# An eighth pair of buffers for split weights, where the last pair of raw buffers was

## The chip, the cores and the metric

The kernel runs on the eight cores of one Trainium2 chip. Each core runs the same program on its own inputs, and no core waits for another. The metric is the device time of the slowest core in microseconds (us). A core has TensorE (PE; PEld is its weight load), VectorE (DVE), ScalarE (ACT), GpSimd (POOL), SyncE (SP), which here issues nearly all transfers, and 16 DMA engines.

## The reference, cut to what matters

Two layers work on 512 tokens of width 1024 in float32. Each layer is a half-step feed-forward block, a mixer, and a second half-step feed-forward block. The first mixer is a differential attention (queries, keys and values of four heads) beside a pool over trailing windows; the second is a short convolution between two gates.

```
x = x + 1/2 * SwiGLU(RMSNorm(x))                   # 1024 -> 2816 -> 1024, four times in all
x = x + W_o[ DiffAttn(heads) || MultiScalePool ]   # layer 0: W_in is 1024 x 2048, W_o is 1024 x 1024
x = x + W_out( B * conv3( C * h ) )                # layer 1: W_in is 1024 x 3072, W_out is 1024 x 1024
```

Every weight is read once by every core: 320 units of 512 KB.

## The kernel before

**Tokens and stages.** A core owns 64 tokens. The first feed-forward block, the keys and the values are computed for all 512 tokens on every core (lines L546 to L548 and L553 to L555 with `gx`); from the attention's scores on a core works on its own tokens and two neighbours (66 rows; L553 to L555 with `ys`, `gs`, `hs`), and in the last feed-forward block on 64 tokens (L570, L571).

**The weight stream.** The weights lie in HBM as 320 units, u = 0 to 319, in the order of use. A unit is 128 partitions of 1024 float32 numbers. From unit 4 on SP loads them in pairs: pair p holds units 2p and 2p+1, one transfer of 1 MB (L456, `load_pair`). The stretches of units are: first feed-forward block 0 to 65, keys 66 to 69, queries 70 to 73, values 74 to 77, pool input 78 to 81, mixer's output 82 to 89 (U_EVEN_OUT = 82), second block 90 to 155, third 156 to 221, second mixer 222 to 253, last block 254 to 319.

**Raw and split buffers.** A pair lands in a pair of raw buffers. ACT then copies a unit into the first half of a split buffer, rounded to the matmul's float type (L944, `whi` or `split_more`), and DVE writes the rest, raw minus rounded, to its second half (L1277, `wlo` or `split_more`). PE uses both halves, three products for each block. Nine units (the set WHOLE: 82, 83, 255, 257, 258, 263, 271, 279, 287) are not split; PE reads them from the raw buffer (L541). A raw pair is free again when DVE has split both its units, or when PE has used a whole one. A split buffer is free when PE has used its unit.

**Where they lie.** Ten raw pairs (`raw`, 20 units) and four split pairs (`whi`, `wlo`) stand from the start. When the first part is over, 64 KB a partition that held `gx`, `values`, `probs`, `qk_tok`, `qk_square`, `qT` and `h` become five more raw pairs (`raw_more`, 40 KB) and three more split pairs (`split_more`, 24 KB). The raw pairs over `gx` open as the values' units are used. The fifth lies over `values` and opens when the attention has weighed the values of all four heads (`o_ps` at 4). The split pairs lie over `probs` (one) and over the queries' and keys' tiles (two).

**The order in which they are used.** `raw_slots` writes the ring of raw pairs out by hand from pair 49 on: 15 places, so that pair p takes the place of pair p - 15 once all are in use. SP issues in the order of the stream: a pair whose place is not free holds up all behind it. Pair 55 waits for PE's use of units 82 and 83, pair 56 for the split of units 84 and 85, pair 57 for 86 and 87, pair 58 for the attention (`o_ps`), pair 59 for the split of units 88 and 89, pair 60 for 90 and 91, pair 61 for 92 and 93. `split_slots` does the same for the split pairs: unit u takes the place of the split unit seven before it.

**Who splits when.** ACT and DVE call `ahead(used, before)` at fixed points of their programs, between their other work. It splits all units whose split buffer was last used by a unit below `used`, and no unit at or above `before`. For most of the second part DVE goes through `lead(end)`, that is `ahead(end - LAG, end + LEAD)` with LAG = 2 and LEAD = 3. ACT has no upper bound there. In the last block DVE gives the upper bound alone and waits for ACT's copy.

```
            def lead(end):
                ahead(end - LAG, end + LEAD)
```

The functions that the change touches follow, with what calls them.

Of the kernel before, what the change touches and what calls it, by code (L numbers as in the profile page):

```python
# [37 lines left out]
HEADS = 4  # L38
# [18 lines left out]
PAD = 5 * UNIT // 16  # L57
RAW = 20
GX_SLOTS = 8
X_SLOTS = 2  # L60
EXTRA = GX_SLOTS + X_SLOTS
SPLIT = 4
MORE_SPLIT = 3
LAG = 2
LEAD = 3
PAIR_LEAD = 5
# [8 lines left out]
U_V = U_Q + 4  # L75
U_U = U_V + 4
U_EVEN_OUT = U_U + 4
# [9 lines left out]
FFN_GU = 2 * NB * FF // UNIT  # L87
FFN_DOWN = FFN_UNITS - FFN_GU
FIRST_EXTRA = U_U + RAW
BEFORE_X = 10  # L90
FIRST_MORE = U_EVEN_OUT + 4
MORE_OVER_H = 2

# [121 lines left out]
def raw_slots():  # L215

    first_extra, pairs = FIRST_EXTRA // 2, RAW // 2
    ring = []
    for i in range(0, GX_SLOTS // 2, 2):
        ring += [pairs + i, pairs + i + 1, i // 2]  # L220
    ring += list(range(GX_SLOTS // 4, BEFORE_X // 2)) + [pairs + GX_SLOTS // 2] + list(range(BEFORE_X // 2, pairs))
    slots, uses, before = [], [], []
    last, count = {}, {}
    for p in range(UNITS // 2):
        slot = p % pairs if p < first_extra else ring[(p - first_extra) % len(ring)]
        if p >= first_extra and slot < pairs:
            slot = (slot + first_extra) % pairs
        for i in range(2):
            slots.append(2 * slot + i)
            uses.append(count.get(slot, 0))  # L230
            before.append(last[slot] + i if slot in last else None)
        count[slot] = count.get(slot, 0) + 1
        last[slot] = 2 * p
    return slots, uses, before


def split_slots():
# [3 lines left out]
    for u in range(UNITS):  # L241
# [3 lines left out]
        else:  # L245
            if u < FIRST_MORE:
                slot = count % SPLIT
            else:
                first = count if first is None else first
                at = (count - first) % (SPLIT + MORE_SPLIT)  # L250
                slot = SPLIT + MORE_SPLIT - 1 - at if at < MORE_SPLIT else (first + at - MORE_SPLIT) % SPLIT
            slots.append(slot)
# [6 lines left out]

def build(nc, x_in, stream, params, w_pool, lambdas, mask_in, windows_in, ident_in, pairs_in, halo_in, out):  # L260
    raw_slot, raw_use, slot_before = raw_slots()
    split_slot, split_before, split_count = split_slots()

    with ExitStack() as ctx:
        def sb(name, shape, dt=F32):
            return ctx.enter_context(nc.sbuf_tensor(name, shape, dt))

        def sem(name):
            return ctx.enter_context(nc.semaphore(name))


        with ExitStack() as later:
            def second_part(name, shape, dt=F32):
                return later.enter_context(nc.sbuf_tensor(name, shape, dt))

            raw_more = second_part("raw_more", [P, EXTRA, UNIT])
            split_more = second_part("split_more", [P, MORE_SPLIT, 2, UNIT], F32R)
        gx = sb("gx", [P, NB, 2, T], F32R)
# [48 lines left out]
        pairs = sb("pairs", [P, OWN])  # L327
# [21 lines left out]

        raw_in = [sem(f"raw_in{i}") for i in range(RAW + EXTRA)]  # L350
        x_in_done = [sem(f"x_in{i}") for i in range(len(X_BLOCKS) - 1)]
# [29 lines left out]
        def landed(u):  # L381

            slot = raw_slot[u]
            return raw_in[slot if u < len(FIRST_KS) else slot - slot % 2], 16 * (raw_use[u] + 1)

        def raw_unit(u):
            slot = raw_slot[u]
            return raw[:, slot, :] if slot < RAW else raw_more[:, slot - RAW, :]

        def split_unit(u):  # L390

            slot = split_slot[u]
            if slot < SPLIT:
                return whi[:, slot, :], wlo[:, slot, :]
            return split_more[:, slot - SPLIT, 0, :], split_more[:, slot - SPLIT, 1, :]

        def splittable(u, used):

            return u < UNITS and (split_before[u] is None or split_before[u] < used)
# [15 lines left out]
        def up_end(f, c):  # L415

            return U_FFN[f] + sum(2 * NB * width // UNIT for _, width in CHUNKS[:c + 1])
# [20 lines left out]
        @block.sync  # L438
        def _(sp):
            def load(u):  # L440
                sp.dma_start(raw_unit(u), stream[u // 2, :, u % 2 * UNIT:(u % 2 + 1) * UNIT]).then_inc(raw_in[raw_slot[u]], 16)

            def load_pair(u):
                for before in slot_before[u:u + 2]:
                    if before in WHOLE:
                        sp.wait_ge(w_used, before + 1)
                    elif before is not None:
                        sp.wait_ge(lo_done, split_count[before])
                slot = raw_slot[u]
                if slot_before[u] is None and slot >= RAW:  # L450
                    if slot < RAW + GX_SLOTS:
                        sp.wait_ge(w_used, U_V + (slot - RAW) // 2 + 1)
                    else:
                        sp.wait_ge(o_ps, HEADS)
                both = raw[:, slot:slot + 2, :] if slot < RAW else raw_more[:, slot - RAW:slot - RAW + 2, :]
                sp.dma_start(both.rearrange("p a n -> p (a n)"), stream[u // 2, :, 0:2 * UNIT]).then_inc(raw_in[slot], 16)  # L456

            def x_blocks(i):
                own = slice(X_BLOCKS[i], X_BLOCKS[i + 1])
                sp.dma_start(x[:, own, :], x_in[:, own, :]).then_inc(x_in_done[i], 16)  # L460

            sp.dma_start(raw_unit(0)[:, 0:CHUNK], stream[0, :, 0:CHUNK]).then_inc(first_half, 16)
            x_blocks(0)
            sp.dma_start(raw_unit(0)[:, CHUNK:], stream[0, :, CHUNK:UNIT]).then_inc(raw_in[raw_slot[0]], 16)
            x_blocks(1)
            for u in range(1, len(FIRST_KS)):
                load(u)
                x_blocks(u + 1)
            for dst, src in ((lam_rows[:, :, :], lambdas), (ident[:, :], ident_in), (mask, mask_in),
                             (windows, windows_in), (pool_w[:, :, :], w_pool), (halo[:, :], halo_in),  # L470
                             (pairs[:, :], pairs_in[:, 0:OWN]), (repeat[:, :], pairs_in[0:OWN, OWN:])):
                sp.dma_start(dst, src).then_inc(consts_in, 16)
            for u in range(len(FIRST_KS), UNITS, 2):
                load_pair(u)
            for n in range(HALVES):
                sp.wait_ge(tok_new, 2 * 4 + n + 1)
                sp.dma_start(out[:, n * CHUNK:(n + 1) * CHUNK],
                             x_tok[0:OWN, n * CHUNK:(n + 1) * CHUNK]).then_inc(stored, 16)
            sp.wait_ge(stored, 16 * HALVES)
# [451 lines left out]
        def _(act):  # L931
            rounded = [0]

            def ahead(used, before=UNITS):

                while rounded[0] < before and splittable(rounded[0], used):
                    u = rounded[0]
                    rounded[0] += 1
                    if u in WHOLE:
                        continue  # L940
                    act.wait_ge(*landed(u))
                    if split_before[u] is not None:
                        act.wait_ge(w_used, split_before[u] + 1)
                    act.activation(split_unit(u)[0], raw_unit(u), ACT.Copy).then_inc(hi_done, 1)  # L944
# [115 lines left out]
            def take_heads(i):  # L1060

                part = slice(i * PAIR_HEADS * P, (i + 1) * PAIR_HEADS * P)
                act.wait_ge(o_ps, (i + 1) * PAIR_HEADS)
                act.activation(act_tok[0:ROWS, 0, part], ps[0:ROWS, O_BANKS[i], part], ACT.Copy)
                act.activation(square_tok[0:ROWS, 0, part], ps[0:ROWS, O_BANKS[i], part],
                               ACT.Square).then_inc(o_squared, 1)

            def round_heads(i):
                act.wait_ge(oT_ps, i + 1)
                act.activation(ys[:, i * PAIR_HEADS:(i + 1) * PAIR_HEADS, 0, :],  # L1070
                               ps[:, OT_BANKS[i], i * PAIR_HEADS * ROWS:(i + 1) * PAIR_HEADS * ROWS]
                               .rearrange("p (a n) -> p a n", n=ROWS), ACT.Copy, scale=sub_gain[:, 0:1]).then_inc(y_hi, 1)
# [33 lines left out]
            take_weights(3)  # L1106
            round_heads(0)
            take_heads(1)
            ahead(U_EVEN_OUT, FIRST_MORE + 3)
            round_heads(1)  # L1110


# [571 lines left out]
```

## Time and profile before

| | |
|---|---|
| median of three runs (lowest, highest) | 791.08 us (789.74, 791.44) |
| the profiled execution | 788.03 us |
| its span on the slowest core, core 5 | 785.8 us |
| spans of the eight cores | 781.1 to 785.8 us |
| busy on core 5: PE, DVE, ACT, POOL | 98%, 68%, 53%, 6% |
| DMA queue of SP | 170.82 MB, 63.5% of 16 engines' span |

The profile is of one execution and its slowest core. A matmul's end is modelled, so a PE that is shown as busy can still be waiting for nothing in particular. The page gives the share of the 16 DMA engines that is busy, and the GB/s moved, for 40 slices of the span; a slice is 19.6 us. What an instruction waited for is inferred from semaphores.

### The profile page before, as it was taken

The page shows a single profiled execution, that of the slowest core. Times are in us where ns is not written, and L with a number is a line of the kernel's source. Part 1 is how long each engine was busy: PE and PEld are TensorE (multiplying, and loading weights), DVE is VectorE, ACT ScalarE, POOL GpSimd, SP SyncE. Part 2 cuts the span into 40 slices and gives each one's busy share as a digit, 9 for nine tenths or more (in the row PEclk, how much of TensorE's full clock was granted, in tenths as well). Part 3 has the DMA queues.
Part 4 walks back from the last instruction along what each step waited for, and adds up shares of the span by engine and source line. Part 5 has one row for each costly group of instructions (what it writes and reads, how often), then busy time and mean ns, then how long its engine had stood idle before and what let it go on. Part 6 is the DMA issues. An engine that isn't in the chain of part 4 may idle for free.

```text
span 785.8 us, 9175 instructions; the slowest of 8 cores (781.1 to 785.8 us)
## 1 busy us (share of the span) xinstructions
PE 768.8 (98%) x3520; PEld 565.5 (72%) x3520; DVE 535.1 (68%) x608; ACT 418.0 (53%) x529; POOL 49.9 (6%) x52
## 2 busy tenths in 40 slices
PE   7999999999999999999999989999999999999997
PEld 6888888888888888888876546575566755647784
DVE  4465444454444544455666788998988989978888
ACT  5442322323223232234484678877777777857895
POOL 2400000000000000002350020000100001000000
PEclk8999999999999999999999999999999999999999
DMA  8992233231232313321356399999999999999995
GB/s 247 341 336 90 94 108 108 73 125 71 107 108 79 126 64 108 107 87 75 112 192 232 118 322 342 348 347 344 326 344 343 344 335 333 345 346 344 327 347 184
DMA packets 25440, 171.46 MB, mean 218 GB/s; under 512 B 3231, under 2 KB 3570, under 8 KB 5172
## 3 DMA queue, kind: packets, MB, share of 16 engines
q1 hardware_dynamic: 25252, 170.82, 63.5%
q8 instruction: 28, 0.46, 0.3%
q14 instruction: 16, 0.13, 0.1%
q10 hardware_dynamic: 144, 0.04, 0.0%
HBM read 170.59 MB, written 0.26 MB: 217 GB/s over the span
## 4 chain that ended last, share of the span: by engine, by line
PE 80%; DVE 10%; DMA 6%; ACT 2%; issue 1%; POOL 0%; SPq 0%; DVEq 0%; ACTq 0%; POOLq 0%
PE ps L546 15%; PE ps L548 15%; PE ps L547 15%; PE ps L553 10%; PE ps L554 10%; PE ps L555 10%; DMA raw<-stream 4%; DVE wlo L1277 3%; DVE split_more L1277 3%; PE ps L570 1%; PE ps L541 1%; DMA x<-x_in 1%; PE ps L571 1%; DVE gx L1285 1%; PE ps L847 1%
## 5 line engine op out<-in xcount | busy, mean ns | idle before, releaser
L944 ACT ACTIVATE whi<-raw 128x1024 fp32r<-128x1024 f32 x171 | 176.5, 1056 | 244.2 <-PE ps L548 227.1
L1277 DVE TENSOR_TENSOR wlo<-raw,whi 128x1024 fp32r<-128x1024 f32 x171 | 207.3, 1237 | 19.4 <-ACT whi L944 19.4
L546 PE MATMUL ps<-gx,whi 128*128 128x512 f32 x348 | 137.3, 395 | 3.7 <-DVE gx L1285 3.7
L547 PE MATMUL ps<-gx,whi 128*128 128x512 f32 x348 | 136.4, 392 | 0.0
L548 PE MATMUL ps<-gx,wlo 128*128 128x512 f32 x348 | 136.4, 392 | 0.0
L546 PEld LDWEIGHTS ps<-gx,whi 128*128 128x128 f32 x348 | 66.0, 190 | 18.3 <-issue 4.7
L1277 DVE TENSOR_TENSOR split_more<-raw,split_more 128x1024 fp32r<-128x1024 f32 x65 | 77.0, 1215 | 0.2
L547 PEld LDWEIGHTS ps<-gx,whi 128*128 128x128 f32 x348 | 66.1, 190 | 13.9 <-issue 0.2
L548 PEld LDWEIGHTS ps<-gx,wlo 128*128 128x128 f32 x348 | 65.9, 189 | 14.0
L944 ACT ACTIVATE split_more<-raw 128x1024 fp32r<-128x1024 f32 x65 | 66.4, 1051 | 4.4 <-PE ps L555 2.4
L546 PE MATMUL ps<-h,whi 128*128 128x512 f32 x176 | 68.5, 389 | 0.0
L547 PE MATMUL ps<-h,whi 128*128 128x512 f32 x176 | 68.5, 389 | 0.0
L548 PE MATMUL ps<-h,wlo 128*128 128x512 f32 x176 | 68.5, 389 | 0.0
L1350 DVE SCALAR_TENSOR_TENSOR x<-ps,x 128x512 f32<-128x512 f32 x56 | 38.5, 690 | 36.7 <-PE ps L548 36.7
L1331 DVE TENSOR_TENSOR ubuf<-ps,R 128x512 f32<-128x512 f32 x22 | 15.2, 690 | 68.5 <-PE ps L548 68.5
L553 PE MATMUL ps<-whi,gs 128*66 128x512 f32 (+1 forms) x140 | 53.1, 379 | 0.8 <-DVE gs L1485 0.6
L554 PE MATMUL ps<-wlo,gs 128*66 128x512 f32 (+1 forms) x140 | 52.9, 378 | 0.0
L555 PE MATMUL ps<-whi,gs 128*66 128x512 f32 (+1 forms) x140 | 52.9, 378 | 0.0
L1277 DVE TENSOR_TENSOR wlo<-raw_more,whi 128x1024 fp32r<-128x1024 f32 x40 | 47.5, 1216 | 1.4 <-ACT whi L944 1.2
L496 POOL TENSOR_TENSOR acc<-acc,squares 128x512 f32<-128x512 f32 x16 | 21.5, 1343 | 353.2 <-ACT squares L1001 335.9
L944 ACT ACTIVATE whi<-raw_more 128x1024 fp32r<-128x1024 f32 x40 | 41.3, 1053 | 3.8 <-PE ps L555 2.1
L1326 DVE TENSOR_TENSOR gbuf<-ps,R 128x512 f32<-128x512 f32 x22 | 15.2, 691 | 38.8 <-PE ps L548 38.8
(220 smaller groups left out, 1229.4 us busy)
## 6 DMA issues: line engine op xcount, KB each, us to landing
raw<-stream SPq DMA_DIRECT2D x119, 1024.0 KB, 16.1
raw_more<-stream SPq DMA_DIRECT2D x39, 1024.0 KB, 22.2
raw<-stream SPq DMA_DIRECT2D x3, 512.0 KB, 11.1
x<-x_in SPq DMA_DIRECT2D x3, 512.0 KB, 11.8
raw<-stream SPq DMA_DIRECT2D x2, 256.0 KB, 3.9
x<-x_in SPq DMA_DIRECT2D x2, 256.0 KB, 4.4
pool_w<-w_pool SPq DMA_DIRECT2D x1, 256.0 KB
out<-x_tok SPq DMA_DIRECT2D x2, 128.0 KB, 2.3
```

Source lines behind the costliest of these rows:

```text
L496: pool.tensor_tensor(acc[:, :], acc[:, :], squares[:, m % 2, :], ALU.add).then_inc(sq_added, 1)
L546: pe.matmul(dst, hi, moving_hi, start=begin, stop=False)
L547: pe.matmul(dst, hi, moving_lo, start=False, stop=False)
L548: return pe.matmul(dst, lo, moving_hi, start=False, stop=end)
L553: pe.matmul(dst, tokens_hi, hi, start=begin, stop=False)
L554: pe.matmul(dst, tokens_hi, lo, start=False, stop=False)
L555: return pe.matmul(dst, tokens_lo, hi, start=False, stop=end)
L944: act.activation(split_unit(u)[0], raw_unit(u), ACT.Copy).then_inc(hi_done, 1)
L1277: dve.tensor_tensor(lo, raw_unit(u), hi, ALU.subtract).then_inc(lo_done, 1)
L1326: dve.tensor_tensor(gbuf[:, :], ps[:, bank, :], R[:, :], ALU.mult).then_inc(gate_scaled, 1)
L1331: dve.tensor_tensor(ubuf[:, :], ps[:, bank + 1, :], R[:, :], ALU.mult).then_inc(up_scaled, 1)
L1350: dve.scalar_tensor_tensor(x[:, m, :], ps[:, DOWN_BANKS[(NB * q + m) % len(DOWN_BANKS)], :], 0.5, x[:, m, :], ALU.mult, ALU.add).then_inc( ...
```

## The change

The fifth pair of `raw_more`, over `values`, goes. `raw_more` shrinks from ten units to eight (32 KB) and `split_more` grows from three pairs to four (32 KB), in the same 64 KB, so the split pair that is new lies over `values`. The ring of raw pairs has 14 places, and pair 58 takes the place of pair 44 (units 88 and 89) in place of the pair over `values`; from there on pair p waits for pair p - 14, so pair 58 waits for what pair 59 waited for, and so on. Unit u takes the split buffer of the split unit eight before it. ACT copies one unit more, unit 89, ahead of `round_heads(1)`, behind its wait for `o_ps`.

```diff
 GX_SLOTS = 8
-X_SLOTS = 2
-EXTRA = GX_SLOTS + X_SLOTS
+EXTRA = GX_SLOTS
 SPLIT = 4
-MORE_SPLIT = 3
+MORE_SPLIT = 4
...
-BEFORE_X = 10
...
-    ring += list(range(GX_SLOTS // 4, BEFORE_X // 2)) + [pairs + GX_SLOTS // 2] + list(range(BEFORE_X // 2, pairs))
+    ring += list(range(GX_SLOTS // 4, pairs))
...
                 if slot_before[u] is None and slot >= RAW:
-                    if slot < RAW + GX_SLOTS:
-                        sp.wait_ge(w_used, U_V + (slot - RAW) // 2 + 1)
-                    else:
-                        sp.wait_ge(o_ps, HEADS)
+                    sp.wait_ge(w_used, U_V + (slot - RAW) // 2 + 1)
...
             take_heads(1)
-            ahead(U_EVEN_OUT, FIRST_MORE + 3)
+            ahead(U_EVEN_OUT, FIRST_MORE + MORE_SPLIT)
             round_heads(1)
```

## Rows read from the trace of the kernel before

**Rows 1.** The page's busy share of the DMA engines in 40 slices.
```profile
DMA  8992233231232313321356399999999999999995
```

**Rows 2.** Stretches of core 5: busy us (count) by engine, clock, DMA share, GB/s.
```profile
444.00:448.00 4.00, 3.74 (x13) 1.41 (x14) 3.33 (x8) 3.07 (x7) 0.82 (x1) 1.00 0.00 0
448.00:450.00 2.00, 1.88 (x13) 1.05 (x12) 1.14 (x3) 0.39 (x1) 0.97 (x2) 1.00 0.05 4
450.00:451.00 1.00, 0.88 (x9) 0.64 (x7) 0.91 (x2) 0.49 (x2) 0.00 (x0) 1.00 0.68 82
451.00:452.00 1.00, 1.00 (x5) 0.63 (x6) 0.42 (x1) 1.00 (x3) 0.00 (x0) 1.00 0.70 213
452.00:456.00 4.00, 3.15 (x16) 1.88 (x15) 1.92 (x4) 2.38 (x4) 0.88 (x2) 1.00 1.02 350
456.00:460.00 4.00, 2.90 (x17) 1.60 (x16) 4.00 (x5) 3.37 (x6) 0.00 (x0) 1.00 0.98 324
460.00:464.00 4.00, 3.37 (x15) 1.81 (x14) 3.35 (x5) 2.64 (x6) 0.01 (x1) 1.00 1.00 322
464.00:468.00 4.00, 3.55 (x20) 1.94 (x17) 3.43 (x6) 2.88 (x4) 3.33 (x3) 1.00 1.00 303
500.00:600.00 100.00, 99.86 (x482) 61.97 (x481) 89.21 (x90) 77.04 (x91) 3.36 (x3) 1.00 0.99 341
774.00:777.00 3.00, 2.46 (x9) 1.47 (x10) 2.87 (x4) 2.07 (x4) 0.00 (x0) 1.00 0.36 153
```

**Rows 3.** Chain that ended last, its last pieces: start us, length us, what.
```profile
743.96 32.98 DMA raw<-stream
...
776.96 1.07 ACT split_more L944
...
778.06 0.98 DVE split_more L1277
```

**Rows 4.** Timeline of SP, core 5: issues of pairs 55, 58, 59, 60 and 61.
```profile
447.99 0.33 SPq L456 DMA_DIRECT2D raw<-stream  x1
...
451.10 0.56 SPq L456 DMA_DIRECT2D raw_more<-stream  x1
...
457.20 0.33 SPq L456 DMA_DIRECT2D raw<-stream  x1
...
460.06 0.33 SPq L456 DMA_DIRECT2D raw<-stream  x1
...
464.35 0.33 SPq L456 DMA_DIRECT2D raw<-stream  x1
```

**Rows 5.** DMA issues at 451.10 and 457.20, core 5: KB each, us to landing.
```profile
raw_more<-stream SPq DMA_DIRECT2D x1, 1024.0 KB, 14.0
...
raw<-stream SPq DMA_DIRECT2D x1, 1024.0 KB, 11.4
```

**Rows 6.** Timeline of DVE: unit 88, then 89 and 90.
```profile
454.77 1.21 DVE L1277 TENSOR_TENSOR split_more<-raw,split_more 128x1024 fp32r<-128x1024 f32 x1
455.91 2.35 DVE L1277 TENSOR_TENSOR wlo<-raw,whi 128x1024 fp32r<-128x1024 f32 x2
```

**Rows 7.** Timeline of ACT around `round_heads(1)` (L1070); idle before it in brackets.
```profile
451.43 1.05 ACT L944 ACTIVATE split_more<-raw 128x1024 fp32r<-128x1024 f32 x1
454.10 0.37 ACT L1070 ACTIVATE ys<-ps,sub_gain 128x132 fp32r<-128x132 f32 x1 [1.62 <-PE ps L875]
```

**Rows 8.** Core 4, issues of pairs 59 (with its us to landing) and 61; span.
```profile
454.12 0.33 SPq L456 DMA_DIRECT2D raw<-stream  x1
...
raw<-stream SPq DMA_DIRECT2D x1, 1024.0 KB, 8.6
...
461.27 0.33 SPq L456 DMA_DIRECT2D raw<-stream  x1
...
core 4: 781.9 us, clock 1.000
```

**Rows 9.** DVE's waits from 456 to 786: us in total, times, longest.
```profile
DVE wlo L1277 <- ACT whi L944: 2.8, 5, 0.7
```

## Prediction

> **What bounds the kernel now.** I read the page's DMA strip first. The DMA engines are full in the first three slices, one to three tenths busy from the 4th to the 20th, and three to six tenths in the next three; from the 24th, which begins at 452 us, they are full to the end but for the last slice [rows 1]. PE is shown 98% busy over the whole span, but that cannot decide here, since a matmul that waits for weights can be drawn as busy; so I looked for the stretch in which data ends last.
>
> The table of stretches shows how the full time begins. From 444 to 448 us nothing is moved, up to 450 next to nothing, then the engines fill within two microseconds, and from 452 on they are 98 to 102% busy at 303 to 350 GB/s; in the long stretch from 500 to 600 us it is 341 GB/s at 0.99 [rows 2]. The stream ends at 777: in the last three microseconds the share is 0.36. The chain that ended last says the same from the other end: its piece before the tail is the last transfer, 743.96 to 776.94, ACT's copy of the unit starts 0.02 us after the landing, and then come two splits, the last products and sums and the store [rows 3]. From the landing to the span's end it is 785.8 - 776.94 = 8.9 us.
>
> That one transfer shows 32.98 us. It is queueing: from 448 us on the pairs 55 to 159 are moved, 105 of them, and the last lands at 776.94, so a pair takes (776.94 - 450) / 105 = 3.1 us, and 33 us are about ten pairs that were issued ahead of it. So the end is set by three things alone: when the stream starts after its pause, whether it runs dry later, and the 8.9 us behind its last landing. Each microsecond of idle DMA engines after 450 us would move the end by a microsecond; a faster PE, ACT or DVE moves nothing.
>
> **What starts the stream.** Pair 55 waits for PE's use of two whole units and is issued at 447.99 [rows 4]. Pairs 56 and 57 follow it before pair 58, whose place in the ring comes behind theirs. Pair 58 waits for the attention and goes out at 451.10. Pair 59 waits for unit 89: DVE splits 88 from 454.77 and 89 and 90 from 455.91 in 2.35 us for both, so 89 is done at 457.1 [rows 6], and the issue is at 457.20 [rows 4].
>
> **The change, part by part.**
>
> *The start.* Pairs 55 to 57 keep their places and their waits: 0.
>
> *Unit 89's copy on ACT.* It comes behind unit 88's copy, which ends at 452.48, and ahead of `round_heads(1)`, before which ACT sat idle for 1.62 us [rows 7]. A copy takes 1.05 us, so it fits with half a microsecond to spare: 0. Without that cover it would delay `round_heads(1)`, the rest of the heads and PE's next unit by up to 1.05 us. DVE then splits 88, 89 and 90 back to back as before [rows 6], so 89 is not done earlier than 457.1.
>
> *The order on DVE.* With seven split buffers the lower condition of `lead(end)` lets DVE take units up to end + 4, with eight up to end + 5, but its bound is end + 2 in both. DVE's list of work is the same, save for one unit more at a turn, which it would have taken next anyway. In the last block DVE goes by its own bound and waits for ACT's copy: from 456 us on such waits are 2.8 us in all, five of them [rows 9]. So the eighth pair lets ACT run further ahead of a DVE that does not follow, and DVE is what frees raw buffers.
>
> *The issues.* From pair 58 on each pair waits for what the next one waited for, and since DVE is not earlier, it goes out when the next one did: pair 58 at 457.20 in place of 451.10, pair 59 at 460.06, pair 60 at 464.35 [rows 4]. Behind the waiting issue on SP's queue stands only the stream itself. Six microseconds later for pair 58 cost something only if the engines have run out of pairs 55 to 57 by then.
>
> *Whether they run out.* Bytes by the table: 8 + 82 + 213 = 303 KB by 452, 4 x 350 more by 456 (1,703), 4 x 324 by 460 (2,999), 4 x 322 by 464 (4,287), 4 x 303 by 468 (5,499) [rows 2]. A pair is 1,049 KB. From an issue to its packets: pair 55's issue at 447.99 shows nearly nothing until 450 and full engines only after 451, so 2 us for the first engine and about 3 for the last.
> - Pair 58: three pairs, 3,146 KB, are through at 460 + 147 / 322 = 460.5. Its packets come at 459.2 to 460.2. Covered.
> - Pair 59: four pairs, 4,194 KB, are through at 463.7; its packets come at 462.1 to 463.1. Covered.
> - Pair 60: five pairs, 5,243 KB, are through at 464 + 956 / 303 = 467.15; its packets come at 466.35 to 467.35. The last engines are up to 0.2 us late.
> - Behind it the queue grows again, since DVE frees a pair faster than 3.1 us while PE works on what is stored (2.35 us for two units back to back [rows 6]). Even before, the pairs of 451.10 and 457.20 waited 14.0 and 11.4 us for their landing, against the 3.1 us that one takes in the stream [rows 5].
>
> So on core 5 I take +0.1 us, between 0 and 0.2. The bound above is a core whose stream is quicker. On core 4 pair 59 lands at 454.12 + 8.6 = 462.7, and what would release pair 60 there is the issue of 461.27, whose packets come at 463.3 to 464.3: 0.6 to 1.6 us dry [rows 8]. But that core's span is 781.9 us, 3.9 below core 5's, so it would still end ahead. The core that ends last is likely one whose stream is slow, and its engines do not run dry. I keep 0 and +1.6 us as ends.
>
> *The late part.* With 14 raw pairs instead of 15 the queue ahead of the last transfer is about nine pairs instead of ten: 0. Behind the landing ACT starts at once and DVE right after it [rows 3], so neither waits for a free split buffer, and the 8.9 us stay: 0.
>
> Sum: 788.03 + 0.1 = 788.1 us for the profiled execution. That execution is 3.05 us below the median of the runs, so I forecast 791.08 + 0.1 = 791.2 us.
>
> **A rule beside it.** The stream's long stretch runs at 341 GB/s [rows 2], and the sum above takes a dry microsecond as lost. The Trainium skill (HBM Reference, Specifications (TRN2)) has two neighbouring cores share one memory, some 358 GB/s each, with about 425 for a core that streams alone. By that rule what a quick core leaves in a dry moment goes to its neighbour, and the sum would be 0 or a little under instead of +0.1; no row here shows two neighbours trading. It changes neither sign nor class.
>
> **The rivals.**
>
> *The stream runs dry at its restart (slower).* Place: 457 to 468 us, pairs 58 to 60 behind units 89, 91 and 93. Core 4's rows speak for it: 0.6 to 1.6 us [rows 8]. Against it: core 5's bytes, which last until the next packets come. It decides where the first three pairs are through before about 459.2 to 460.2 us on the core that ends last, which needs (3,146 - 303) / 8.2 to / 7.2 = 347 to 395 GB/s from 452 on, against 324 to 350 here [rows 2]. If two such gaps of the larger size came in a row on the last core, +3.2 us; the middle of the case is +2, so 793.1 us. The Trainium skill (Perfetto Trace Analysis, Optimization Strategy) says that gaps on the engine that should be saturated can mean too few buffers. By it a raw pair should not be taken from the DMA engines; the pause of 444 to 450 us bears that out for the place, and no gap behind it does.
>
> *The last transfer's issue sets the end (slower).* Read literally, the chain makes 33 us of one transfer that starts when its buffer comes free at 743.96 [rows 3]. Pair 159 now takes the place of pair 145 instead of 144, one pair later, 3.1 us: 794.2 us. Against it stands the strip, full from 452 on [rows 1]: an issue that is later finds a queue that is one shorter.
>
> *The splits set the end (faster).* If PE's and DVE's work, and not the stream, decided the late part, an earlier copy would take away DVE's waits for ACT, 2.8 us at most [rows 9]: 788.3 us. Against it: the last copy begins 0.02 us after the landing [rows 3], so nothing of ACT or DVE is late at the end.
>
> That the change does nothing is inside the forecast: DVE's bound keeps the eighth pair from being used for more than ACT's lead.
>
> **How the numbers follow.** About 0.2%, 1.6 us, is what a measurement of this kernel can tell from no change; the three runs span 1.7 us. The forecast (a full stream with the same start) gets 0.79. The dry restart gets 0.11, since core 4 shows that it can happen but not on the core that counts. The literal chain gets 0.03. The splits as the bound get 0.07. So faster 0.07, same 0.79, slower 0.14. The forecast's own range is the spread of the runs around 791.2, with the 1.6 us of the bound above in part: 789.7 to 792.2. Going to the middle of the dry restart above and a little under the fastest run below leaves less than 2 in 10 out: 789.3 to 793.1.
>
> **What would show it.** Right: the DMA share stays near 1.00 in each stretch from 452 to 774 us; pair 58 is issued near 457.2 and pair 60 near 464.3; transfers of that time take some 3 us less from issue to landing than the 11.4 to 14.0 us of before; the last landing is near 777 and the tail 8.9 us; ACT's copy of unit 89 stands at 452.4 with `round_heads(1)` still at 454.1. Wrong: stretches between 459 and 470 with a share well under 1 on the slowest core, or a last landing that moves by over 1.6 us, or a last copy that starts later than its landing. A start of the stream other than 448 us would overturn the sum at its root: all of it rests on that start being untouched.

## The result, and the profile after

The kernel after takes 792.57 us (median of 20 runs), the kernel before 790.85 us (20 runs on the same chip). Over the runs that compare, the ratio is 1.0015 [1.0008, 1.0022]: 0.0015 x 790.85 = 1.2 us slower, between 0.6 and 1.7. On another chip the same two kernels gave 1.0007 [0.9998, 1.0015], 0.55 us, not clear of zero. The forecast was 791.2 us, +0.1 us against its base; the class "within 0.2%" came out, near its slow edge. 792.57 us lies above the forecast's own range of 789.7 to 792.2 and inside the wider one of 789.3 to 793.1. Executions in which the chip granted some cores a mean clock below 0.97 are left out of every ratio, and four of the runs below met no others.

The profiled execution of after took 792.93 us, with spans of 786.1 to 791.1 us; the slowest core is 6. The page's strip of the DMA engines looks like that of [rows 1]:

```profile
DMA  8993233232333323231567499999999999999994
```

The strip is too coarse for the question. The stretches of core 6 (columns as in [rows 2]) show the restart:

```profile
448.00:450.00 2.00, 1.88 (x12) 1.01 (x11) 1.14 (x3) 0.39 (x1) 1.26 (x2) 1.00 0.39 66
450.00:451.00 1.00, 1.00 (x10) 0.89 (x10) 1.00 (x2) 0.37 (x1) 0.00 (x0) 1.00 1.00 328
452.00:456.00 4.00, 3.15 (x16) 1.88 (x15) 1.90 (x4) 3.32 (x5) 0.88 (x2) 1.00 0.99 328
456.00:460.00 4.00, 2.91 (x16) 1.64 (x15) 4.00 (x5) 3.37 (x6) 0.00 (x0) 1.00 0.98 287
460.00:464.00 4.00, 3.35 (x15) 1.79 (x14) 3.35 (x6) 2.65 (x4) 0.00 (x0) 1.00 0.96 297
464.00:468.00 4.00, 3.77 (x20) 2.07 (x18) 3.44 (x5) 2.87 (x6) 3.35 (x3) 1.00 0.99 311
468.00:472.00 4.00, 3.75 (x16) 2.25 (x17) 4.00 (x5) 3.98 (x5) 0.00 (x0) 1.00 0.96 305
500.00:600.00 100.00, 99.86 (x481) 61.99 (x480) 89.23 (x90) 77.01 (x91) 3.36 (x3) 1.00 0.99 338
```

On this core almost nothing is lost: the share stays at 0.96 to 0.99. Its stream starts faster than core 5's of [rows 2]: full from 450 us, where that one showed 0.68 up to 451 and 0.70 up to 452.

The issues on SP's queue, core 6 (L451 is L456 of before; pairs 55, 58, 59 and 60):

```profile
448.28 0.33 SPq L451 DMA_DIRECT2D raw<-stream  x1
...
457.49 0.33 SPq L451 DMA_DIRECT2D raw<-stream  x1
...
460.36 0.33 SPq L451 DMA_DIRECT2D raw<-stream  x1
...
464.65 0.33 SPq L451 DMA_DIRECT2D raw<-stream  x1
```

Pairs 58, 59 and 60 go out 9.2, 12.1 and 16.4 us behind pair 55, which are exactly the distances of pairs 59, 60 and 61 in [rows 4]. Each is issued when the next one was. Their times to the landing (KB, us; pairs 58 and 59) fall from the 14.0 and 11.4 us of [rows 5]:

```profile
raw<-stream SPq DMA_DIRECT2D x1, 1024.0 KB, 7.3
...
raw<-stream SPq DMA_DIRECT2D x1, 1024.0 KB, 7.5
```

A transfer that waits less behind others is not a faster one: it says that the queue has shrunk. When pairs 58 to 61 are issued, three earlier pairs have not landed on core 5 of before, and two on core 6 of after.

ACT and DVE, core 6, answer to [rows 6, 7]:

```profile
451.71 2.00 ACT L939 ACTIVATE split_more<-raw 128x1024 fp32r<-128x1024 f32 x2
...
454.39 0.37 ACT L1065 ACTIVATE ys<-ps,sub_gain 128x132 fp32r<-128x132 f32 x1 [0.68 <-PE ps L870]
...
455.07 2.35 DVE L1272 TENSOR_TENSOR split_more<-raw,split_more 128x1024 fp32r<-128x1024 f32 x2
```

Unit 89's copy, the second of the two at 451.71, fills the gap (ACT's idle time falls from 1.62 to 0.68 us), and `round_heads(1)` starts 6.1 us behind pair 55's issue, as before (454.10 - 447.99). The end of the chain:

```profile
749.06 33.14 DMA raw<-stream
782.20 0.02 issue
782.22 1.07 ACT split_more L939
...
783.32 0.98 DVE split_more L1272
```

It is [rows 3] again, and the tail is 791.1 - 782.20 = 8.9 us.

So where is the time? Not on core 6's restart, but on cores whose stream starts ahead of their neighbour's. Core 1 of after (pair 55 issued at 445.15):

```profile
448.00:450.00 2.00, 1.88 (x9) 1.15 (x9) 0.49 (x2) 1.96 (x4) 0.69 (x2) 1.00 1.02 422
452.00:454.00 2.00, 1.92 (x9) 1.16 (x10) 2.00 (x3) 2.00 (x3) 0.00 (x0) 1.00 1.08 373
454.00:456.00 2.00, 1.07 (x5) 0.39 (x3) 2.00 (x4) 1.42 (x2) 0.00 (x0) 1.00 0.41 135
```

Core 0 of the same trace:

```profile
448.00:450.00 2.00, 1.88 (x14) 1.25 (x12) 1.60 (x3) 0.37 (x1) 0.37 (x1) 1.00 0.17 49
454.00:456.00 2.00, 1.77 (x8) 1.10 (x9) 2.00 (x3) 2.00 (x3) 0.00 (x0) 1.00 0.96 266
456.00:458.00 2.00, 1.24 (x6) 0.46 (x4) 2.00 (x3) 1.58 (x2) 0.00 (x0) 1.00 0.98 401
```

While core 0 moves 49 GB/s from 448 to 450 us, core 1 runs at 422. (Each core's times count from its own first instruction, and no row shows how far two cores' zeros lie apart; that such stretches coincide is read from rates that move against each other.) The last of its engines ends pair 57 at 456.2, most of them sooner, and pair 58, issued only at 454.36, is not there to follow: the engines are 0.41 busy. [Rows 8] showed a core of that kind, core 4, whose pair 58 was out in time.

### The profile page after: what moved, and what is told of

It reads as the page before. It is cut to its first block, busy times and chain, and to the rows that moved or that the text cites. A ratio compares the mean times of both kernels' runs of the same rounds, so it can differ in the third digit from the quotient of the medians.

```text
span 791.1 us, 9175 instructions; the slowest of 8 cores (786.1 to 791.1 us)
## 1 busy us (share of the span) xinstructions
PE 772.3 (98%) x3520; PEld 568.8 (72%) x3520; DVE 534.5 (68%) x608; ACT 418.6 (53%) x529; POOL 50.0 (6%) x52
## 4 chain that ended last, share of the span: by engine, by line
PE 75%; DVE 11%; DMA 9%; ACT 2%; issue 1%; POOL 0%; SPq 0%; DVEq 0%; ACTq 0%; POOLq 0%
PE ps L541 15%; PE ps L542 15%; PE ps L543 15%; PE ps L548 10%; PE ps L549 10%; PE ps L550 10%; DMA raw<-stream 8%; DVE wlo L1272 3%; DVE split_more L1272 3%; DMA x<-x_in 1%; DVE gx L1280 1%; ACT gx L993 1%; DVE x L1345 1%; ACT split_more L939 0%; PE ps L807 0%
## 5 line engine op out<-in xcount | busy, mean ns | idle before, releaser
L939 ACT ACTIVATE whi<-raw 128x1024 fp32r<-128x1024 f32 x166 | 172.3, 1056 | 252.7 <-PE ps L543 225.5
L1272 DVE TENSOR_TENSOR wlo<-raw,whi 128x1024 fp32r<-128x1024 f32 x166 | 201.6, 1240 | 21.0 <-ACT whi L939 21.0
L1272 DVE TENSOR_TENSOR split_more<-raw,split_more 128x1024 fp32r<-128x1024 f32 x80 | 94.5, 1216 | 0.3 <-ACT split_more L939 0.2
L939 ACT ACTIVATE split_more<-raw 128x1024 fp32r<-128x1024 f32 x80 | 80.9, 1051 | 7.0 <-DMA raw<-stream 5.1
L548 PE MATMUL ps<-whi,gs 128*66 128x512 f32 (+1 forms) x128 | 47.8, 373 | 0.8 <-DVE gs L1480 0.7
L549 PE MATMUL ps<-wlo,gs 128*66 128x512 f32 (+1 forms) x128 | 47.7, 373 | 0.0
L550 PE MATMUL ps<-whi,gs 128*66 128x512 f32 (+1 forms) x128 | 47.7, 372 | 0.0
L548 PE MATMUL ps<-split_more,gs 128*66 128x512 f32 (+1 forms) x112 | 43.5, 388 | 0.6 <-DVE gs L1480 0.5
L549 PE MATMUL ps<-split_more,gs 128*66 128x512 f32 (+1 forms) x112 | 43.2, 386 | 0.0
L550 PE MATMUL ps<-split_more,gs 128*66 128x512 f32 (+1 forms) x112 | 43.2, 386 | 0.0
```

The source lines that it names most:

```text
L548: pe.matmul(dst, tokens_hi, hi, start=begin, stop=False)
L549: pe.matmul(dst, tokens_hi, lo, start=False, stop=False)
L550: return pe.matmul(dst, tokens_lo, hi, start=False, stop=end)
L1272: dve.tensor_tensor(lo, raw_unit(u), hi, ALU.subtract).then_inc(lo_done, 1)
```

## The experiments

Three theories. **Stream**: the end is set by when the stream starts, how long it runs dry behind that, and its rate; the change costs what it makes dry. **Depth**: one raw pair less lowers the stream's rate throughout. **Splits**: ACT and DVE set the end, and earlier copies help. All kernels stand against before on the same chip: 787.99 us for runs 1 to 4, 787.62 us on another chip for runs 5 to 8.

**1. Before, unchanged: the measure of the comparison.**

> The kernel before, unchanged, once more, as the measure of what a run alone can differ by and for a second trace. Three theories are on the table for the measured +0.15%. Stream: the end is set by when the transfers start after their pause near 444 us and by how long the DMA engines then run dry; the change lets them run dry a little at the restart. Depth: a queue that is one pair shorter lowers the rate of the whole stream (the trace after shows 337 to 338 GB/s in every stretch, the one of before 340 to 346). Splits: the work on ACT and DVE sets the end. All expect 1.000 within 0.1% here. Stream expects that this trace too may show 337 to 339 GB/s, the rate being a matter of the execution; depth expects 340 to 346 again.

788.46 us, 1.000 [0.999, 1.001].

**2. Pair 58 and the eight behind it wait for the pair two places later.** Before, with SP's wait added for pairs 58 to 66:

```diff
+                if 58 <= u // 2 < 67:
+                    for other in (u - 26, u - 25):
+                        ...  # its split, or PE's use of a whole unit
```

> The kernel before, with pairs 58 to 66 held back on SP until the units of the pair 13 before are split (before: 15, changed kernel: 14). The suspected cost is doubled at the restart alone; behind pair 66 all 15 raw pairs are in use again. By the issue times and bytes of the first trace the engines should be dry for 2.2 us ahead of pair 58, 1.2 ahead of pair 59 and hardly behind that. Stream: +3.4 us, between +2.5 and +4.5 (ratio 1.003 to 1.006). Depth: +0 to +1, since the queue is as long as before for nine tenths of the stream. Splits: 0.

791.54 us, 1.0048 [1.0034, 1.0062]: +3.8 us where 3.4 were expected. Pairs 58 and 60 go out 12.1 and 18.7 us behind pair 55. The stretches of its core 1 show what that leaves:

```profile
456.00:460.00 4.00, 3.27 (x17) 1.88 (x18) 3.35 (x5) 2.90 (x5) 0.00 (x0) 1.00 0.32 107
460.00:464.00 4.00, 4.00 (x22) 2.48 (x21) 3.96 (x5) 2.63 (x5) 2.81 (x2) 1.00 0.73 256
```

Buffers, splits and late queue are as before, so dry time at the restart alone moves the end, nearly one for one: 4.45 us dry in the mean over the cores against 0.17, and the mean span of the eight cores over the compared executions goes from 783.4 to 787.6 us.

**3. Before, with the ring places of pairs 55 and 56 exchanged.** Pair 55 then waits for the splits of units 84 and 85, which come earlier, and pair 56 for PE's use of units 82 and 83.

```diff
-    ring += list(range(GX_SLOTS // 4, BEFORE_X // 2)) + [pairs + GX_SLOTS // 2] + ...
+    ring += [3, 2, 4] + [pairs + GX_SLOTS // 2] + ...
```

> The kernel before with two places of the ring exchanged: pair 55 takes the place of pair 42 (units 84 and 85, split at 443.9 us) and pair 56 that of pair 41 (the whole units 82 and 83, used at 448), so the pause of the transfers ends 4.1 us earlier for one pair. Nothing else changes. Stream: one pair more is through by the time that pair 56 goes out, -3.1 us (between -2 and -4, ratio 0.995 to 0.9975). Depth: the same. Splits: 0, since no split or product comes earlier.

785.23 us, 0.997 [0.9958, 0.9981]: 2.4 us faster than before, and so faster than after too. Its core 1:

```profile
444.00:448.00 4.00, 4.00 (x16) 1.65 (x15) 3.35 (x7) 2.77 (x5) 1.45 (x2) 1.00 0.75 262
448.00:452.00 4.00, 3.76 (x22) 2.33 (x21) 2.24 (x4) 1.97 (x4) 0.91 (x3) 1.00 0.74 262
...
456.00:460.00 4.00, 2.91 (x16) 1.41 (x14) 3.61 (x5) 3.37 (x6) 0.00 (x0) 1.00 0.95 336
```

The stretch in which core 5 of before moved nothing [rows 2] is three quarters full. A gap of about a microsecond follows, from 448 to 452 us, before pair 56's packets come; behind it the engines stay nearly full, since pair 58 is out early. So the order of the places, with the same buffers, made part of the pause.

**4. After, with the same exchange** (`ring += [3, 2] + list(range(4, pairs))`).

> The changed kernel with the same exchange of two places. Pair 55 goes out near 443.9, but pair 58 still near 457.2, so pairs 55 to 57 are through some 3 us earlier and the engines wait for pair 58's packets, about 3 us dry. Stream: the gain of the exchange is lost again; against the kernel before +0 to +1.5 us (1.000 to 1.002), and 2 to 3 us above the exchange in the kernel before. Depth: the gain of 3.1 us stays and 1.2 us are lost as in the change, -1.9 us (0.9975). Splits: as the changed kernel, +1.2 us.

788.58 us, 1.0008 [0.9999, 1.0018]: none of the gain of the third run is left. Its core 2 starts as early (0.81 busy from 444 to 448 us), but then:

```profile
452.00:456.00 4.00, 2.99 (x12) 1.56 (x12) 4.00 (x5) 3.74 (x4) 0.00 (x0) 1.00 0.38 115
```

Pair 57 lands at 453.98 and pair 58 is issued at 454.68. The pair of buffers that the change takes is what would have bridged it: with it the exchange is worth 0.3%, without it nothing.

**5. After, unchanged, on the chip of runs 5 to 8.**

> The changed kernel once more, beside the kernel before on the same chip. Stream (the end is set by when the transfers start, by how long the engines run dry, and by the rate they find): +0.5 to +1.7 us (1.0006 to 1.0022), dry time of 0.5 to 1 us a core between 448 and 475 us against 0.2 before, and from 530 us on the 340 to 341 GB/s that the kernel before and its variants show on this chip; the 337 to 338 of the first trace of the changed kernel would then belong to the chip it ran on. Depth (a shorter queue lowers the rate throughout): 337 to 338 GB/s to the end here too.

788.27 us, 1.0007 [0.9998, 1.0015]. Its long stretch on core 0, and ahead of it that of the first run's core 3 (before):

```profile
500.00:600.00 100.00, 99.86 (x482) 61.97 (x481) 89.19 (x90) 77.03 (x91) 3.36 (x3) 1.00 1.00 341
```

```profile
500.00:600.00 100.00, 99.86 (x481) 62.13 (x480) 89.17 (x90) 77.93 (x91) 3.36 (x3) 1.00 1.00 341
```

Both 341 GB/s: the 338 of the profiled execution above does not come with the shorter queue. It may belong to that chip, on which before too takes 790.85 us, against 787.6 to 788.0 on the other two; no trace of before is known to be from there. That is against Depth.

**6. The order of issues alone.** Before, its buffers untouched, pairs 58 to 66 waiting for the units of pair p - 14 (the diff of run 2 with `u - 28`, `u - 27`).

> The kernel before, with pairs 58 to 66 held back on SP until the units of the pair 14 before are split, as in the changed kernel; all 15 raw pairs and seven split pairs stay, and from pair 67 on nothing is held back. Stream: the whole cost of the change is in these nine issues, +0.5 to +1.7 us as in the changed kernel (1.0006 to 1.0022). Depth: the queue is back to its length behind pair 66, so at most a fifth of the cost, 0 to +0.3 us (1.000).

788.37 us, 1.0004 [0.9995, 1.0013]; by the time of the slowest core this tells it neither from before nor from after. The spans of all eight cores do. Their mean over the compared executions on this chip is 783.1 us for before (31 executions), 784.6 for after (run 5, 11 executions) and 784.6 for this run (10): +1.5 us [1.2, 1.8] and +1.4 us [1.2, 1.7], with 95% intervals from resampling the executions. The nine issues alone cost what the change costs, and that is about the dry time: 1.42 us in this run's trace and 1.62 in run 5's, against 0.17 in run 1's. The loss is not even: from before to after the core that ends first goes from 780.8 to 783.1 us in the mean, the one that ends last from 785.6 to 786.2.

Its trace says the same: pairs 58 and 60 go out 9.2 and 16.4 us behind pair 55, the engines are 1.42 us dry, and core 2 shows after's gap:

```profile
460.00:464.00 4.00, 4.00 (x21) 2.40 (x20) 4.00 (x5) 2.65 (x5) 1.82 (x1) 1.00 0.93 328
464.00:468.00 4.00, 3.52 (x19) 1.95 (x18) 3.44 (x5) 2.88 (x5) 1.54 (x3) 1.00 0.67 219
```

The dry time thus comes from the wait; the new split pair is not needed for it.

**7. After, with units 88 and 89 split sooner.** They get the split buffers that are free first, ACT copies them earlier (its three changed calls of `ahead` are left out here), and DVE splits them ahead of its normalization of the heads.

```diff
-                slot = SPLIT + MORE_SPLIT - 1 - at if at < MORE_SPLIT else (first + at - MORE_SPLIT) % SPLIT
+                slot = (7, 6, first % SPLIT, (first + 1) % SPLIT, 5, 4, (first + 2) % SPLIT, (first + 3) % SPLIT)[at]
...
-            ahead(U_EVEN_OUT, FIRST_MORE + MORE_OVER_H)
+            ahead(U_EVEN_OUT, FIRST_MORE + MORE_OVER_H + 1)
             norm_heads(1)
+            ahead(U_EVEN_OUT, FIRST_MORE + MORE_OVER_H + 2)
             rest_of_heads(1)
```

> The changed kernel with units 88 and 89 in the split buffers 0 and 1, free since 438 us, and 90 and 91 over the attention's tiles; ACT copies 88 and 89 in its idle time near 447 and 449, DVE splits them ahead of norm_heads(1) and of rest_of_heads(1). Unit 89 is then done near 454.8 in place of 457.1, and pairs 58 to 60 go out 2.0 to 2.4 us earlier; the heads come up to 0.4 us later. Stream: the engines no longer run dry, so the cost of the change is gone: 0 us against the kernel before (0.999 to 1.001), 1.2 below the changed kernel. Depth: +1.2 us stays (1.0015).

788.46 us, 1.0007 [0.9997, 1.0018]: no better than after in time, a miss. Pair 58 goes out 1.6 us sooner on every core (7.6 instead of 9.2 us behind pair 55). Pair 60, which waits for unit 93, goes out 15.7 us behind pair 55 on six cores, 0.7 us sooner than in after, but 17.0 on cores 0 and 2. These two are also the ones that end last, at 785.8 and 786.0 us; the other six end at 784.3 at most. Core 0:

```profile
452.00:456.00 4.00, 2.42 (x10) 1.23 (x9) 2.95 (x4) 2.38 (x4) 0.63 (x1) 0.89 0.99 334
456.00:460.00 4.00, 4.00 (x17) 2.37 (x16) 2.25 (x3) 1.83 (x4) 0.00 (x0) 0.68 1.02 348
```

The granted clock fell to its lower level, 1.2 GHz, for 3.4 us in all on these two cores; in the traces of before and after it fell on no core between 22 and 750 us. On the other six pair 66 lands 41.1 us behind pair 55, as in before (41.3), and the mean span is 783.0 us. So in this trace the sooner splits win back the loss where the clock stays, and the two cores on which it falls set the end. No trace shows whether it was so in the other executions.

**8. Runs 7 and 4 together: sooner splits and the exchange.**

> The same, with the exchange of the places of pairs 55 and 56 as well (pair 55 goes out near 443.9). With pair 58 at 454.9 its packets come at 457 to 458, where pairs 55 to 57 are through at some 457. Stream: the exchange's gain, which the changed kernel alone lost, comes back: -2 to -3 us against the kernel before (0.9962 to 0.9975). Depth: -1.2 to -1.9 us.

788.36 us, 1.0004 [0.9993, 1.0015]; 2 to 3 us of gain were expected and did not come. Its core 1:

```profile
452.00:456.00 4.00, 2.42 (x10) 1.17 (x9) 2.96 (x4) 2.27 (x3) 0.50 (x1) 0.89 0.68 244
456.00:460.00 4.00, 4.00 (x17) 2.31 (x15) 2.25 (x3) 1.94 (x4) 0.00 (x0) 0.68 0.74 264
460.00:464.00 4.00, 3.88 (x17) 2.10 (x16) 3.74 (x5) 2.64 (x5) 0.74 (x1) 1.00 0.75 260
464.00:468.00 4.00, 3.54 (x19) 1.98 (x18) 3.44 (x5) 2.88 (x5) 2.61 (x3) 1.00 0.56 193
```

The gaps are not gone but spread, here over all four stretches: pair 58, out at 454.17, and pair 59, out at 458.58, are still too late for a stream that started 4 us sooner, and pair 60, out at 463.63, leaves the last gap. What is won at one late pair is waited for at the next. Cores 0 and 1 are again two on which the clock fell (0.89 and 0.68 above) and pair 60 was late, 17.0 us; but on the other six, where it goes out at 15.7, the engines are still 4.1 us dry in the mean.

**9 to 12. Depth in the late part, and a longer lead of DVE.** One kernel is before with pairs 112 to 159 waiting for the units of pair p - 11 (the diff of run 2 with 112, 160 and `u - 22`, `u - 21`); the other is run 8 with

```diff
-                ahead(end - LAG, end + LEAD)
+                ahead(end - LAG, end + (2 * LEAD if end <= U_FFN[0] else LEAD))
```

> The kernel before, with pairs 112 to 159 held back on SP until the units of the pair 11 before are split (before: 15), so that the queue is four pairs shorter in the last 150 us and untouched before that. By the issue and landing times of the first trace the queue still holds a pair or more at each issue. Stream (a queue that doesn't run dry costs nothing): 0 us, 1.000 within 0.1%. Depth (a shorter queue lowers the rate; one pair less for the whole stream was +1.2 us): some +2 us for four pairs over nearly half of it (1.0025).

> The changed kernel with the early splits of units 88 and 89 and the exchange of pairs 55 and 56, and with DVE's bound in the first turn raised from three units to six, so that units 91 to 93 are split ahead of the first sum of the turn and 94 and 95 a little earlier. The run without the raised bound gained nothing, and its trace has pair 60 go out as late as in the changed kernel, since unit 93 is split behind the second sum. Stream: with pair 60 some 4 us earlier the next late place is pair 61 or 62, 1 to 1.7 us dry, so of the exchange's 3.1 us some 1 to 2 come back: -1 to -2 us against the kernel before (0.9975 to 0.9987). If it is not that place: 0 to +0.5 us as without the raised bound.

Both ran twice; of the second time:

> The kernel before, with pairs 112 to 159 held back on SP until the units of the pair 11 before are split (before: 15), so that the queue is four pairs shorter in the last 150 us and untouched before that; once more, since the chip granted a lower clock in all executions of the first time. By the issue and landing times of the first trace the queue still holds a pair or more at each issue. Stream (a queue that doesn't run dry costs nothing): 0 us, 1.000 within 0.1%. Depth (a shorter queue lowers the rate; one pair less for the whole stream was +1.2 us): some +2 us for four pairs over nearly half of it (1.0025).

> The changed kernel with the early splits of units 88 and 89 and the exchange of pairs 55 and 56, and with DVE's bound in the first turn raised from three units to six, so that units 91 to 93 are split ahead of the first sum of the turn and 94 and 95 a little earlier; once more for the same reason. Stream: with pair 60 some 4 us earlier the next late place is pair 61 or 62, 1 to 1.7 us dry, so of the exchange's 3.1 us some 1 to 2 come back: -1 to -2 us against the kernel before (0.9975 to 0.9987). If pair 60 is not that place: 0 to +0.5 us as without the raised bound.

No ratio came of any of them. The two kernels took 859.9 and 866.1 us the first time, beside 859.6 of before, and 838.6 and 844.3 the second time, beside 840.5; nothing is read from these times. Whether four pairs less in the late part cost anything, and whether a longer lead closes the second gap, stays open.

The traces of the others side by side. Each number is a mean over the eight cores, counted from the issue of the pair that waits for units 82 and 83 (pair 55; 56 where the places are exchanged). "Dry" is idle time of the 16 DMA engines, from 3.5 to 30 us behind that issue, divided by 16; the last two columns are the time from pair 66's landing to the last one, and the tail.

| kernel | pair 58 out | pair 60 out | dry | pair 66 lands | to the last | tail |
|---|---|---|---|---|---|---|
| before (profiled) | 3.1 | 12.1 | 0.18 | 41.3 | 287.9 | 8.95 |
| before, run 1 | 3.1 | 12.1 | 0.17 | 41.4 | 287.7 | 8.94 |
| after (profiled) | 9.2 | 16.4 | 0.90 | 42.9 | 290.4 | 8.90 |
| after, run 5 | 9.2 | 16.4 | 1.62 | 42.2 | 288.3 | 8.92 |
| run 6 | 9.2 | 16.4 | 1.42 | 42.4 | 288.1 | 8.86 |
| run 2 | 12.1 | 18.7 | 4.45 | 45.3 | 288.4 | 8.86 |
| run 3 | 3.1 | 12.1 | 1.00 | 39.1 | 288.3 | 8.91 |
| run 4 | 9.2 | 16.4 | 4.16 | 42.5 | 287.7 | 8.87 |
| run 7 | 7.6 | 16.0 | 0.82 | 41.6 | 287.9 | 8.88 |
| run 8 | 7.6 | 16.0 | 4.39 | 41.8 | 288.0 | 8.88 |

Pair 60's 16.0 in runs 7 and 8 is a mean of two values, 15.7 and 17.0. Runs 1 to 8 agree within 0.7 us from pair 66 to the last and within 0.1 us in the tail. Whatever the edits do, they have done by then. Stream stands; Depth falls for one pair of fifteen; Splits has nothing to show: after's earlier copy gains nothing, run 2 moves the end with the splits' buffers untouched, and what run 7's sooner splits win on six cores goes with sooner issues, which is Stream.

## Why the prediction was nearly right, and which term was too small

**Start of the stream, 0: not touched by the edit, but not the constant it was taken for.** Pair 55 goes out between 444.4 and 448.0 us on the cores of before, and between 444.8 and 448.3 on those of after; the core that ends last is in both the one on which it goes out last. Runs 1 and 5 show 444.5 to 448.0 and 444.4 to 447.1. The traces show what sets it apart: the clock that TensorE was granted near 14 us. First core 5 of before, then its core 4, which issues pair 55 at 444.89:

```profile
12.00:16.00 4.00, 0.81 (x3) 0.68 (x3) 1.69 (x3) 2.40 (x4) 0.41 (x1) 0.76 1.01 367
16.00:20.00 4.00, 4.00 (x11) 3.12 (x10) 3.57 (x3) 3.20 (x5) 2.20 (x2) 0.50 0.99 276
```

```profile
12.00:16.00 4.00, 3.78 (x17) 2.85 (x16) 2.72 (x4) 3.60 (x5) 1.70 (x2) 1.00 0.96 304
```

Core 5 spends 6.8 us at the lower level, 1.2 GHz. In the four traces of before and after, the 20 cores without such a stretch issue pair 55 at 444.4 to 445.4 us, the eight with 3.4 us of it at 446.1 to 447.3, and the four with 6.8 us at 448.0 to 448.3. The 448 us on which the prediction rests are those of one such core.

**Copy of unit 89 and order on DVE, 0: right.** The copy ends before `round_heads(1)`, and DVE is not earlier. DVE's waits for ACT's copies into `whi`, core 6 from 456 to 786 us (in total, times, longest), are those of [rows 9] but for 0.6 us:

```profile
DVE wlo L1272 <- ACT whi L939: 2.2, 2, 1.8
```

DVE's waits for ACT's squares (`square_tok`) grew from 4.4 to 7.8 us in the same stretch, which the prediction did not look at; the last copy and the tail do not show it.

**The issues: right** to a tenth of a microsecond, as the distances above show.

**Dry time, +0.1 us: too small, and here the step failed.** The prediction has the sentence: "The core that ends last is likely one whose stream is slow, and its engines do not run dry." The bytes were counted at core 5's 303 to 350 GB/s [rows 2], a rate at which both neighbours stream and pair 55's packets come slowly. On after's core 6, whose neighbour, core 7, issues pair 55 within 0.2 us of it (448.08), that count holds: 0.38 us dry. It doesn't hold where one of two neighbours starts ahead. In run 5, core 1 starts ahead of core 0:

```profile
450.00:452.00 2.00, 1.15 (x7) 0.72 (x6) 1.04 (x2) 1.44 (x3) 0.00 (x0) 1.00 1.05 434
454.00:456.00 2.00, 0.90 (x8) 0.48 (x7) 2.00 (x3) 1.36 (x4) 0.00 (x0) 1.00 0.32 49
456.00:458.00 2.00, 1.37 (x7) 0.59 (x6) 1.35 (x4) 2.00 (x4) 0.00 (x0) 1.00 0.87 303
```

Core 0 of the same run, which is its slowest:

```profile
450.00:452.00 2.00, 2.00 (x10) 1.22 (x9) 0.59 (x2) 2.00 (x4) 0.88 (x2) 1.00 0.98 348
452.00:454.00 2.00, 1.15 (x8) 0.65 (x6) 0.98 (x3) 1.33 (x3) 0.00 (x0) 1.00 1.01 315
454.00:456.00 2.00, 2.00 (x10) 1.20 (x9) 2.00 (x3) 2.00 (x4) 0.00 (x0) 1.00 0.98 410
456.00:458.00 2.00, 0.91 (x7) 0.40 (x6) 2.00 (x3) 1.37 (x3) 0.00 (x0) 1.00 1.13 401
458.00:460.00 2.00, 1.58 (x10) 0.72 (x7) 1.35 (x3) 2.00 (x5) 0.00 (x0) 1.00 0.68 221
```

Core 1 is through with its pairs at 434 GB/s and falls to 49. Core 0 then rises from 315 to 410 and 401, is through with its own pairs sooner for it, and falls to 221: 1.28 us dry in all, on the core that ends last. Dryness passes from the quick neighbour to the slow one here; in after's trace above core 0 does not rise at once (266, then 401). The rule that the prediction weighed, of the Trainium skill (HBM Reference, Specifications (TRN2)), has two neighbours share one memory, some 358 GB/s each and about 425 for one alone; the trace agrees in kind where core 1 of after moves 422 GB/s while core 0 moves 49, and where the long stretches show 338 to 341 on each. It does not where run 5's cores 0 and 1 show 348 and 434 in one stretch, together more than twice 358; with two zeros of time that no row aligns, that sum is rough. The rule was taken as a softener, and it is one for bytes, but it also takes the margin from the core that was thought to have it.

Over the cores of both traces of before and both of after, grouped by how long the engines stay empty behind pair 55's issue (under 2 us, 11 cores each time, or over 2 us, 5 cores each time): pair 66's landing moves from 40.95 to 42.38 us on the quick starters, and from 42.14 to 42.88 on the late ones. The quick ones lose more, 1.43 against 0.74 us; with this scatter that alone would not show it, but the spans under run 6 do: 2.3 us on the core that ends first, 0.7 on the one that ends last. After's core 6 is a quick starter too (1.2 us empty), and its pair 66 lands 42.7 us behind its issue where such cores had 41. With 0.38 us dry, what it lost there is rate (287 to 328 GB/s), not dry time.

The mean landing is 42.9 - 41.3 = 1.6 us later in the profiled pair and 42.2 - 41.4 = 0.8 in runs 5 and 1, which are of two chips with the same 341 GB/s; the end moved by 1.2 and 0.55. In place of 0.1 us the term measured 1.2 on the first chip (0.6 to 1.7) and 0.55 on the other (-0.2 to 1.2), where the mean span of the cores moved by 1.5; all three lie inside its bound of 1.6. The sign, the wider range and the class held; that is in part luck, since the mechanism that ran is the one that was given 0.11, at a size small enough for the class. Most of the difference of the two profiled executions, 792.93 - 788.03 = 4.9, is not the change's: behind pair 66 the mean over the cores is 290.4 - 287.9 = 2.5 us longer, by the rate of that one execution, which run 5 does not show, and pair 55's issue is in the mean 446.7 - 445.2 = 1.5 us later there, against 0.2 (445.6 - 445.4) in runs 5 and 1. Six of the eight cores had the early stretch at 1.2 GHz in after's trace, one in before's.

**Late queue and tail, 0: right.** The tail is 8.9 us in each kernel, and pair 159's later place costs nothing that shows above the scatter where the rate is the same (287.7 and 288.3 us to the last landing, in a spread of 287.7 to 288.4 over runs 1 to 8).

**The rivals.** The restart that runs dry is what happened, at +1.2 and +0.55 in place of its +2 us. Its condition, 347 to 395 GB/s on the core that ends last, is met on run 5's core 0: 315, 410 and 401 from 452 to 458 us, 375 in the mean, and the gap follows. On after's core 6 it is not met. The literal chain is out: pair 159's issue moved, and the tail behind its landing did not. The splits as the bound are out by the end of after's chain, where the last copy again starts 0.02 us behind the landing, and by run 2.

## What to carry to other kernels

A buffer of a stream that is full has no price as long as the queue holds; its worth is the margin at the place where the stream restarts. Count that margin on every core and at the rate that a core reaches while its neighbour is silent, not on the slowest core at the shared rate: here one pair of cover, 3.1 us of the stream, became 0.9 to 1.6 us of dry time a core against 0.2. And ask what the margin could buy before it is spent: with the pair kept, an exchange of two ring places was worth 0.3%, and with it gone the same exchange gave nothing. Last, read an edit's worth from all cores: the slowest of eight hid in runs 6 and 7 what the others showed.

## What the runs showed of the hardware

- Two neighbours' rates move against each other at a restart, mostly within 2 us: 422 GB/s while the other moved 49 (after, cores 1 and 0), 410 and 401 when the other fell to 49 (run 5, cores 0 and 1), and 338 to 341 each over 100 us with all cores streaming.
- In the first 3.5 us behind pair 55's issue, after the pause, the engines are empty for 1.1 to 1.7 us on some cores and for 2.4 to 2.7 us on others (11 and 5 of 16 in two traces of before, the same in two of after); runs 2, 6 and 7 also show values of 1.9 to 2.1. Which core it is changes from run to run; why, no run shows.
- The same kernel, after, streams at 338 GB/s in one execution and, on another chip, at 341; before is 3 us slower on the first chip too.
- Early in the kernel, near 14 us, the granted clock falls to the lower of its two levels, 1.2 GHz, for 3.4 or 6.8 us on some cores and not on others, and pair 55 goes out about 2 and 3 us later there, 430 us further on. PE had been busy for 0.81 of 4 us on core 5 of before around the fall, and for 3.78 of 4 on core 4, where the clock stayed. Which cores it meets changes from run to run.
- In run 8 the granted clock of core 1 was 0.89 of 2.4 GHz from 452 to 456 us and 0.68 to 460, so in part at 1.2 GHz. PE had been busy for 3.76 of 4 us up to 452 and then for 2.42 of 4; by 460 to 464 the clock was back at 1.00. Yet run 5's core 1 kept 1.00 where PE was busy for 0.90 of 2 us, so the cause is not settled.
